# Packed rotary queries for one score product, and half of a projection put off to a later point

### Which function is being tuned?

```python
def retention_mixer(x, ...):
    ...
    return (jax.nn.silu(g) * yn) @ w_out          # 256x2048 @ 2048x1024

def mla_mixer(x, ...):
    ...
    q_rope = rotary(q_rope, positions)             # 8 heads x 64
    k_rope = rotary(k_rope[:, :, None, :], positions)[:, :, 0, :]   # 64, shared by the heads
    s = einsum('bqhd,bkhd->bhqk', qn, k_nope) + einsum('bqhd,bkd->bhqk', qr, k_rope)
    ...

def peer_ffn(x, w_q, sub_keys, u, v):
    ...
    h = gelu(einsum('thkd,td->thk', u[eidx], xb))
    return einsum('thk,thkd->td', gate * h, v[eidx])

for i in range(2):
    mix = retention_mixer(h, ...) if i == 0 else mla_mixer(h, ...)
    h = layer_norm_2(ALPHA * h + mix)
    h = layer_norm_2(ALPHA * h + peer_ffn(h, ...))
```

### What does the change do?

Two parts. First, the rotated query halves are copied within SBUF by eight small DMAs (four from GpSimd, four from ScalarE) into tiles QP that hold both halves of two heads; the keys are rotated directly into that layout (KRM is two tiles instead of eight), and one product a head and query tile takes the place of two. Second, the first two blocks of the retention's output weights (half c = 0, k = 0 to 7) leave the stream and are loaded by ScalarE's queue into the arena (HELDW, over QK) once the retention scores are done. So they stay at hand, and the eight products of tile 1 with them are put off into `rest`, after the completion of tile 0. The rows of G are rotated by two, so that the slots 6 and 7 lie over HELDW; `slot_free` opens all eight rows at once, and GpSimd holds the slots from 4 on until both tiles are projected, in both layers.

```diff
+        HELDW = AR[:, 0:2 * TILES * P].rearrange("p (b a n) -> p b a n", a=TILES, n=P)
+        QP = region(88, 4)
+        def row(s):
+            return (s + 2) % RING
...
-            def project(x, kt, c, k, tt, b0, stop=False):
-                q = c * kt + k
+            def project(x, kt, c, k, tt, b0, stop=False, start=None):
+                q = c * kt + k - (8 if kt == 16 else 0)
                 b = b0 + q // 4
...
+                if q < 0:
+                    w = HELDW[:, (q + 8) // 4, q % 4 * 4:q % 4 * 4 + 4, :].rearrange("p a b -> p (a b)")
...
+            pe.wait_ge(held_loaded, 16 * 2)
...
             turn(3)
-            for k in range(12):
-                last = project(YG, 16, 0, k, 1, out0)
+            for k in range(8, 12):
+                last = project(YG, 16, 0, k, 1, out0, start=(k == 8))
...
-                        last.then_inc(slot_free, RING - 2)
+                        last.then_inc(slot_free, RING)
...
-                pe.sem_inc(slot_free, 2)
...
-            peer(0, YG, 16, out0, [(1, 0), (1, 1)], [(1, k) for k in range(2, 16)])
+            peer(0, YG, 16, out0, [(1, 0), (1, 1)],
+                 [(1, k) for k in range(2, 8)] + [(0, k) for k in range(8)] + [(1, k) for k in range(8, 16)])
...
             token_major(CN[:, 3:5, :], 2, 2)
-            need_input()
+            pe.wait_ge(packed_even, 16 * 4)
+            pe.wait_ge(packed_odd, 16 * 4)
...
-                    nc.tensor.matmul(o, QR[:, e // 4, qt * P:(qt + 1) * P], KRM[:, e % 4, :], start=False, stop=False)
-                    last = nc.tensor.matmul(o, QR[:, 2 + e // 4, qt * P:(qt + 1) * P], KRM[:, 4 + e % 4, :],
+                    last = nc.tensor.matmul(o, QP[:, e // 2, qt * P:(qt + 1) * P], KRM[:, e % 2, :],
                                             start=False, stop=True)
...
+            def pack(q):
+                for j in range(2):
+                    at = q % 2 * 64 + j * 32
+                    nc.gpsimd.dma_start(QP[at:at + 32, q // 2:4:2, :], QR[q * 32:q * 32 + 32, 2 * j:2 * j + 2, :])\
+                      .then_inc(packed_even, 16)
...
+                if layer:
+                    pool.wait_ge(rotated, 1)
+                    for q in (0, 2):
+                        pack(q)
...
+                            if par == 0 and s == RING // 2:
+                                pool.wait_ge(projected, TT * (layer + 1))
...
-                                G[:, s % RING, :], None, uv,
+                                G[:, row(s), :], None, uv,
...
+            act.wait_ge(scores_ready, RET_HEADS)
+            for b in range(2):
+                act.dma_start(HELDW[:, b, :, :], ret_out_held[b]).then_inc(held_loaded, 16)
...
+                if s == 1:
+                    act.wait_ge(rotated, 1)
+                    for q in (1, 3):
+                        for j in range(2):
+                            at = 64 + j * 32
+                            act.dma_start(QP[at:at + 32, q // 2:4:2, :], QR[q * 32:q * 32 + 32, 2 * j:2 * j + 2, :])\
+                               .then_inc(packed_odd, 16)
...
-            rotate_mla(KR, (0, 1), CC[:, 5:7, :])
-            for r in range(2):
-                for q in range(4):
-                    v.tensor_scalar(KRM[:, 4 * r + q, :], KR[:, r, :], col("quarter", q), None, ALU.mult)
+            v.tensor_tensor(RA[:, 0, :], CC[:, 5, :], COS[:, 1, :], ALU.mult)
+            link(v.tensor_tensor(RB[:, 0, :], CC[:, 6, :], SIN[:, 1, :], ALU.mult))
+            link(v.scalar_tensor_tensor(KR[:, 0, :], RB[:, 0, :], col("sign"), RA[:, 0, :], ALU.mult, ALU.add))
+            for q in range(2):
+                v.tensor_scalar(KRM[:, q, :], KR[:, 0, :], col("half", q), None, ALU.mult)
...
-            dve.sem_inc(input_ready, 1)
+            dve.sem_inc(rotated, 1)
```

More of the change, by code:

```diff
@@ L62 @@
           ("br_pool", 4), ("br_sgu", 4), ("w_out", 4), ("ffn_in", 22), ("ffn_out", 11), ("ple", 1),
-          ("ple_gate", 4), ("ret_qk", 8), ("ret_v", 8), ("ret_g", 8), ("ret_out", 8), ("peer_q0", 5),
+          ("ple_gate", 4), ("ret_qk", 8), ("ret_v", 8), ("ret_g", 8), ("ret_out", 6), ("peer_q0", 5),
           ("mla_in_uq", 6), ("mla_k", 1), ("mla_v", 1), ("mla_out", 4), ("peer_q1", 5)]
@@ L72 @@
          ("kv_norm", 2), ("ffn_g0", 8), ("ffn_b0", 8), ("freq_ret", 1),
-         ("freq_mla", 1), ("quarter", 4)]
+         ("freq_mla", 1), ("sign", 1), ("half", 2)]
 COL, _n = {}, 0
@@ L180, in repeat, with build @@
         c.leave(times)
-def build(nc, stream, first_heads, keys, cols, rows, x_cm, p_cm, sgu_wt, rcnt_in, positions, decay, uv0, uv1, out):
+def build(nc, stream, first_heads, ret_out_held, keys, cols, rows, x_cm, p_cm, sgu_wt, rcnt_in, positions, decay, uv0, uv1, out):
     ctx = ExitStack()
@@ L252, in build @@
         CN = region(7, 5)
-        KR = region(12, 2)
+        KR = region(12, 1)
         QN = region(14, 12)
@@ L260, in build @@
         OM = region(56, MLA_HEADS)
-        KRM = region(86, 8)
+        KRM = region(86, 2)
+        QP = region(88, 4)
         G = region(0, RING, 2 * D)
@@ L332, in build @@
         tokens_ready = sem("tokens_ready")
+        held_loaded = sem("held_loaded")
         early_loaded, third_loaded = sem("early_loaded"), sem("third_loaded")
@@ L349, in build @@
         keys_loaded = sem("keys_loaded")
+        rotated, packed_even, packed_odd = sem("rotated"), sem("packed_even"), sem("packed_odd")
         head_scored = sem("head_scored")
@@ L618, in turn @@
                         ring.filled(last)
-            def project(x, kt, c, k, tt, b0, stop=False):
-                q = c * kt + k
+            def project(x, kt, c, k, tt, b0, stop=False, start=None):
+                q = c * kt + k - (8 if kt == 16 else 0)
                 b = b0 + q // 4
[L624 to L627, removed]
+                if q < 0:
+                    w = HELDW[:, (q + 8) // 4, q % 4 * 4:q % 4 * 4 + 4, :].rearrange("p a b -> p (a b)")
+                else:
+                    if tt == 0 and q % 4 == 0:
+                        pe.wait_ge(w_full[b % SLOTS], 16 * (b // SLOTS + 1))
+                    w = WR[:, b % SLOTS, q % 4 * 4:q % 4 * 4 + 4, :].rearrange("p a b -> p (a b)")
+                return nc.tensor.matmul(AUX[2 * tt + c][:, :], x[:, k, tt * P:(tt + 1) * P], w,
+                                        start=(k == 0) if start is None else start, stop=stop)
             def add_residual(c, tt, stop):
@@ L642, in _ @@
             out0 = t[0] // TILES
-            t[0] += 2 * KT * KT * TILES // TILES
+            t[0] += 6 * TILES
+            pe.wait_ge(held_loaded, 16 * 2)
             for k in range(12):
@@ L647, in _ @@
                 last = project(YG, 16, 0, k, 0, out0)
-                if k == 0:
+                if k == 8:
                     last.then_inc(w_free[(out0 - 1) % SLOTS], 1)
             turn(3)
-            for k in range(12):
-                last = project(YG, 16, 0, k, 1, out0)
-                if k % 4 == 3:
-                    last.then_inc(w_free[(out0 + k // 4) % SLOTS], 1)
+            for k in range(8, 12):
+                last = project(YG, 16, 0, k, 1, out0, start=(k == 8))
+            last.then_inc(w_free[out0 % SLOTS], 1)
             pe.wait_ge(heads_gated, 4)
@@ L662, in _ @@
                 if k == 0:
-                    last.then_inc(w_free[(out0 + 3) % SLOTS], 1)
+                    last.then_inc(w_free[(out0 + 1) % SLOTS], 1)
             add_residual(1, 0, True).then_inc(projected, 1)
@@ L712, in peer @@
                 rest = list(rest)
-                base = b0 + (2 * kt // 4 - 4)
+                base = b0 + (2 if kt == 16 else 0)
                 def some(count):
@@ L717, in some @@
                         c, k = rest.pop(0)
-                        last = project(x, kt, c, k, 1, b0, k == kt - 1)
-                        q = c * kt + k - (base - b0) * 4
-                        if q % 4 == 3 and q < 15:
+                        last = project(x, kt, c, k, 1, b0, (c, k) not in rest and all(c != other for other, _ in rest),
+                                       start=False if kt == 16 else None)
+                        q = c * kt + k - (kt if kt == 16 else 0)
+                        if q % 4 == 3 and 0 <= q < 15:
                             last.then_inc(w_free[(base + q // 4) % SLOTS], 1)
@@ L726, in peer @@
                     project(x, kt, c, k, 1, b0)
-                add_residual(0, 1, lead[0][0] == 1)
+                add_residual(0, 1, False)
                 add_residual(1, 1, False).then_inc(residual_added, 1)
@@ L773, in weigh_slot @@
                     last = nc.tensor.matmul(AUX[2 * tt + c][:, :], DG[:, slot, :],
-                                            G[:, slot, D + c * 512:D + (c + 1) * 512], start=False, stop=closes)
+                                            G[:, row(slot), D + c * 512:D + (c + 1) * 512], start=False, stop=closes)
                 last.then_inc(slot_free, 1)
@@ L1773, in slot_dots @@
```

(17 more changed lines are left out.)

### What did one profiled run look like?

One profiled execution on the slowest core, in us unless ns is written; L12 is line 12 of the kernel. 1 busy time (PEld: TensorE's weight loads), 2 busy tenths in 40 slices (PEclk: granted clock), 3 DMA queues, 4 the chain that ended last, 5 costly groups with the idle time before them and its releaser, 6 DMA issues.

```text
span 2362.0 us, 23326 instructions
## 1 busy us (share of the span) xinstructions
PE 2137.4 (90%) x7050; PEld 1289.5 (55%) x7050; DVE 1203.4 (51%) x2896; ACT 685.9 (29%) x1490; POOL 617.3 (26%) x545
## 2 busy tenths in 40 slices
PE   9999998999999999999887788889999998887876
PEld 8868887888884845444442222258644443322222
DVE  3983113000250036666666666634466666666674
ACT  1112101100110113343444343433243444343442
POOL 0210000000000002444444444400144555444442
PEclk9999999999999999999999999999999999999999
DMA  5444342444354326999999999973499999999997
GB/s 221 145 158 154 141 151 99 160 143 154 132 222 151 141 91 277 421 421 421 421 422 421 421 422 422 422 324 107 173 421 421 421 422 422 422 421 422 422 422 320
DMA packets 97992, 702.55 MB, mean 297 GB/s; under 512 B 11008, under 2 KB 11264, under 8 KB 12800
## 3 DMA queue, kind: packets, MB, share of 16 engines
q0 software_dynamic: 73728, 536.90, 54.7%
q1 hardware_dynamic: 21168, 149.43, 17.5%
q10 hardware_dynamic: 3024, 15.27, 1.7%
HBM read 700.51 MB, written 1.05 MB: 297 GB/s over the span
## 4 chain that ended last, share of the span: by engine, by line
PE 55%; DMA 31%; ACT 5%; issue 5%; DVE 3%; POOL 0%; DVEq 0%; POOLq 0%; ACTq 0%
DMA arena<-uv,expert_index 31%; PE acc L431 30%; PE aux L773 11%; PE acc L459 4%; PE aux L627 3%; PE acc L695 2%; ACT arena L1198 1%; ACT arena L1201 1%; PE acc L783 1%; ACT L1198 1%; ACT L1190 1%; DVE arena L1774 1%; DVE arena L1399 1%; POOL arena L971 0%; PE acc L672 0%
## 5 line engine op out<-in xcount | busy, mean ns | idle before, releaser
L773 PE MATMUL aux<-arena 128*128 128x512 f32 x2048 | 1007.8, 621 | 187.8 <-ACT arena L1201 182.8
L971 POOL DMA_INDIRECT arena<-uv,expert_index x512 | 591.7, 1156 | 1088.2 <-PE aux L773 619.5
L1774 DVE SCALAR_TENSOR_TENSOR arena<-arena 128x1024 f32<-128x1024 f32 x512 | 633.4, 1237 | 428.3 <-DMA arena<-uv,expert_index 426.8
L773 PEld LDWEIGHTS aux<-arena 128*128 128x128 f32 x2048 | 366.3, 192 | 730.0 <-ACT arena L1201 442.1
L431 PE MATMUL acc<-x,w_ring 128*128 128x256 f32 x2352 | 514.4, 381 | 10.0 <-DVE x L1356 4.8
L431 PEld LDWEIGHTS acc<-x,w_ring 128*128 128x128 f32 x2352 | 449.6, 191 | 73.8 <-issue 6.1
L1198 ACT ACTIVATE arena<-ident,dots 128x128 f32<-128x128 f32 x512 | 205.3, 401 | 705.6 <-DVE arena L1774 703.7
L431 PE MATMUL acc<-arena,w_ring 128*128 128x256 f32 x1032 | 224.3, 379 | 3.7 <-DVE arena L1463 1.6
L431 PEld LDWEIGHTS acc<-arena,w_ring 128*128 128x128 f32 x1032 | 195.7, 190 | 31.7 <-issue 2.6
L1201 ACT ACTIVATE arena<-arena,gate 128x128 f32<-128x128 f32 x512 | 205.5, 401 | 17.0
L957 POOL IOTA arena<- 128x512 int32 x1 | 0.6, 557 | 529.8 <-DVEq L1523 529.8
(11 more groups left out here) (260 smaller groups left out, 1179.2 us busy)
## 6 DMA issues: line engine op xcount, KB each, us to landing
w_ring<-stream SPq DMA_DIRECT2D x141, 1024.0 KB
arena<-uv,expert_index POOLq DMA_INDIRECT x512, 14.9
first_query_weights<-first_heads ACTq DMA_DIRECT2D x4, 1024.0 KB, 14.8
row_vectors<-rows ACTq DMA_DIRECT2D x3, 1024.0 KB, 12.8
scratch<-keys ACTq DMA_DIRECT2D x2, 1024.0 KB, 6.8
x<-first_heads ACTq DMA_DIRECT2D x2, 1024.0 KB, 4.8
arena<-rows ACTq DMA_DIRECT2D x1, 1024.0 KB, 4.7
out<-arena SPq DMA_DIRECT2D x4, 256.0 KB, 5.0
```

The lines of the kernel that those rows point to most:

```text
L773: last = nc.tensor.matmul(AUX[2 * tt + c][:, :], DG[:, slot, :], G[:, slot, D + c * 512:D + (c + 1) * 512], start=False, stop=closes)
L971: pool.indirect_dma_start(G[:, s % RING, :], None, uv, bass.IndirectOffsetOnAxis(ap=EIDX[:, par, s:s + 1], axis=0),).then_inc(gathered[s % ...
L1774: v.scalar_tensor_tensor(G[:, slot, 0:D], G[:, slot, 0:D], 1.0, HTM[:, tt, :], ALU.mult, ALU.mult, accum_out=HD[:, slot:slot + 1]).then_in ...
```

### How long did it take before?

| what | value |
|---|---|
| time, median of 3 runs | 2361.03 us (2359.1 to 2362.63) |
| profiled execution, its own time | 2363.76 us |
| its span in the profile | 2362.0 us |
| busy: TensorE, VectorE, ScalarE, GpSimd | 90%, 51%, 29%, 26% |
| chain that ended last | PE 55%, DMA 31%, ACT 5%, issue 5%, DVE 3% |
| gathers: number, bytes | 512, 536.90 MB |
| DMA rate in the gather stretches | 421 to 422 GB/s |
| key load of 1 MB, from issue to landing | 6.8 us |
| granted TensorE clock, mean | 0.988 |

### Did it help?

The edit hardly moved the run time (-0.33%).

The changed kernel takes 2351.54 us (median of 7 runs, 2351.28 to 2353.57) against 2360.08 us for the kernel before, measured beside it: 8.5 us less. The ratio of the runs is 0.9967, with a 95% interval of 0.9955 to 0.9978, so 0.33% faster. In the two profiled executions the span fell from 2362.0 to 2351.6 us, with a granted clock of 0.988 in both.

A forecast was written before the change was run, and what follows sets the result against it. DMA was taken to bound each gather stretch and TensorE the work before it; 6.0 us from attention plus 4.5 from retention gave 10.5 us, so 2350.5 us, 8 times in 10 between 2346.5 and 2357.5.

The forecast's parts named there:

- The dropped products are on the chain: Attention scores: 16 dropped products at 0.43 us each on TensorE, 6.9 us together, of which 6.0 us are gained.
- new wait: Attention scores: one score now waits on the exponentials, for which 0.9 us is taken off the gain.
- The eight copies hide behind the products of the values: Attention: 9.6 us from rotation end to first score hold four GpSimd issues of about 1.3 us and the landing.
- The gather stretch is bound by DMA from its first gather on: Both gather stretches: DMA limits at 420 GB/s, 2.5 us per 1.05 MB gather, and the end follows the start.
- Of the 6.9 us won ahead of the first gather 4.5 stay: Retention: the first gather is issued 6.9 us earlier, at 901.2, and 4.5 us of that counts as gain.
- The first half: Retention, fifth gather held: earlier gathers and weight blocks fill DMA 12 to 15 us; it runs dry some 2 us around 918.
- The second half: Retention: the ninth slot still comes free at about 931.4 us, and the DMA queue should just reach that.

### Why the prediction held, and which step of it was off

The measured outcome has two causes that add up. The larger is the attention: one score product fewer for each head and query tile, 16 in all at 0.43 us on TensorE, the engine on the chain of waits there. The stretch from the first score to the output projection fell from 32.57 to 26.44 us, and with the packing alone the kernel was 5.2 us faster. The smaller is the retention: the first gather goes out 7.0 us earlier, but only 2 to 4 us of that reach the second mixer; with the put-off alone the kernel was 3.0 us faster, in an interval from 0 to 4.5. The two together measured 8.5 us, 2360.08 to 2351.54. The forecast was a gain of 10.5 us, to 2350.5; that the time came within 1.0 us of it is in part luck, as the kernel before took 2360.08 us when it was measured beside the changed one, and not the 2361.03 that the forecast was taken from.

- **The dropped products are on the chain, worth 6.9 us less 0.9 for a new wait.** Held: 6.1 us in the scores. Part of the rest is the new wait: TensorE stood 0.31 us before 1629.43 us for the exponentials of the first head. From the output projection to the end the time was the same (699.7 and 700.1 us), so the gain reached the second stretch whole, as forecast. With each packed product made twice and everything else kept, the scores took 32.58 us again and the gain of the attention was gone.
- **The eight copies hide behind the products of the values.** Held, with more room than forecast. The copies were issued from 1615.91 us to about 1618.6 (GpSimd's four in 2.23 us, where the forecast had about 1.3 each), and they land some 2.5 us after their issue. The first score, at 1625.42, was released by ScalarE's last evacuation, which began at 1624.68, and not by them. The list of DMA issues of the changed kernel has their landing (KB each, median us to landing):

```profile
arena<-arena ACTq DMA_DIRECT2D x4, 64.0 KB, 2.6
arena<-arena POOLq DMA_DIRECT2D x4, 64.0 KB, 2.4
```

  "DMA: Bandwidth & Descriptors" of the Trainium skill, section "Anatomy of one DMA — SWDGE (gpsimd) path", puts a DMA from GpSimd at a fixed 2.0 us or so plus its bytes at 436 GB/s; for 64 KB that makes an estimate of 2.15 us, and the trace nearly agrees with 2.4.
- **The gather stretch is bound by DMA from its first gather on, so its end follows its start.** Only in part: that holds while the queue does not run dry, and it ran at 283 GB/s from 928 to 932 us, where the kernel before had 420.
- **Of the 6.9 us won ahead of the first gather 4.5 stay: DMA runs dry for some 2 us while the fifth gather is held, and the ninth comes just in time.** The first half held (1.7 us of DMA time are missing from 908 to 928 us), but with some luck: four gathers and two or three weight blocks at 2.5 us each make 15 to 17.5 us, and the forecast put 12 to 15. The second half is the step that was off: the ninth gather did not come in time, and behind 928 us another 3.4 us are missing. VectorE's dot products of the eighth and the ninth slot show it. Before the change:

```profile
940.53 1.23 DVE L1774 SCALAR_TENSOR_TENSOR arena<-arena 128x1024 f32<-128x1024 f32 x1 [3.23 <-DMA arena<-uv,expert_index]
...
943.03 1.23 DVE L1774 SCALAR_TENSOR_TENSOR arena<-arena 128x1024 f32<-128x1024 f32 x1 [0.86 <-DMA arena<-uv,expert_index]
```

  And after it:

```profile
933.26 1.22 DVE L1812 SCALAR_TENSOR_TENSOR arena<-arena 128x1024 f32<-128x1024 f32 x1 [0.31 <-DMA arena<-uv,expert_index]
...
940.70 1.22 DVE L1812 SCALAR_TENSOR_TENSOR arena<-arena 128x1024 f32<-128x1024 f32 x1 [5.80 <-DMA arena<-uv,expert_index]
```

  The eighth slot came 7.3 us earlier, the ninth only 2.3. (An estimated 2.5 of the 7.3 us are a 1 MB weight block that was moved along with the eighth gather before the change, and behind it after.) What caps the gain is the ring of eight rows, the buffers that the gathers fill and the weighing frees. The ninth gather needs the first weighing, and that hangs on TensorE's total work, which the change leaves as it was: the ninth gather left 73.6 us after the start of the retention's last turn, before and after. The queue did have work until about then. But the forecast put at nothing what follows: the time from an issue to its data (an estimated 2.6 us, from 143 GB/s instead of 421 in the window from 908 to 912 us of the kernel before, whose first gather left at 908.10), and the 3.73 us from the ninth gather to the tenth (931.26 to 934.99).

Three runs bear on that step. With four products put off instead of eight, the first gather was 3.4 us later, the missing DMA time 1.4 instead of 5.1 us, and the gather stretch as short (635.6 us from the ninth gather to the second mixer, against 636.5), at 0.9961 of the kernel before (0.9947 to 0.9974): the second four products gave nothing that could be measured. With the gathers held from the third slot instead of the fifth, the dip behind 928 us vanished and the early one grew, to 6.8 us missing in all. The second mixer came 1.9 us later, and the kernel took 2355.71 us, as much as with the packing alone (2355.66): a hold that early takes the whole gain, as far as the times show. In the changed kernel the lead was lost between the eighth slot and the ninth, which speaks for the ring; no run does without the hold, so its own share there stays open. With the exponentials of one search moved behind the fourth gate, the tenth gather followed the ninth after 2.07 us instead of 3.73, and the stretch was 2.2 us shorter in the one profile taken; the times of the runs could not tell that gain from none.

The row that showed the limit ahead of time was in the trace of the kernel before, and the prediction had read it: the ninth gather, issued at 931.41 us after 4.11 us of waiting for TensorE. What the queue still had to do at that moment was the most that an earlier start could gain: the eighth slot's dot product began 9.1 us after that issue before the change, and 2.0 us after it in the changed kernel.

### What carries over to other kernels?

Where a ring of buffers feeds a saturated queue, as here, an earlier start is worth at most the work that the queue still holds when the first buffer comes free: read that moment off the trace, and bring forward no more than that. Reordering that leaves an engine's total work ahead of that moment as it was does not move it. A product dropped from an engine on the chain pays nearly in full (6.1 of 6.9 us here), if the data for its replacement can be moved behind work that is there anyway.

### What did the runs show of the hardware?

- A change of function on ScalarE, to exponentials and back, cost two table loads of 1.28 us. The timeline of ScalarE in the changed kernel, around the exponentials of the second search:

```profile
927.88 0.40 ACT L1232 ACTIVATE arena<-arena,gate 128x128 f32<-128x128 f32 x1
928.29 1.28 ACT L1221 ACT_TABLE_LOAD   x1
929.59 0.31 ACT L1221 ACTIVATE exp_top<-top_pairs,minus_top 128x16 f32<-128x16 f32 x1
929.80 0.19 ACT L1221 ACTIVATION_READ_ACCUMULATOR exp_top<-top_pairs,minus_top 128x1 f32 x1
930.01 1.28 ACT L1229 ACT_TABLE_LOAD   x1
931.30 0.40 ACT L1229 ACTIVATE arena<-ident,dots 128x128 f32<-128x128 f32 x1
```

  Half a microsecond of exponentials puts 3.0 us between two gates (928.29 to 931.30). "ScalarE: Activation LUTs" of the Trainium skill, section "What ACT_TABLE_LOAD costs", gives about 1.28 us for the load and 1.38 us more for a drain. The loads agree; a drain does not show here: the load at 928.29 us starts 0.01 us after the instruction ahead of it ends, and the next instruction starts 0.01 to 0.02 us after each load.
- TensorE's clock makes steps in the total far ahead of anything that the change touches. One stage of 64 products of 128x256 took 27.91 us in the profile before (from 626.03) and 29.59 us in the profile after (from 624.20). The granted clock from 620 to 628 us, a mean over that window, was 1.00 and 0.79 in them (the two levels are 2.4 and 1.2 GHz), and TensorE had been idle for about 2.5 of those 8 us in both.
